# The last feed-forward stage of a stream step: the down product formed by seven quarter products in fifteen of sixteen blocks

### What does this kernel compute?

```python
D_MODEL, SEQ, DEC_SEQ, D_FF = 1024, 1024, 64, 4096
def block_output(x, o_r, o_a, attn_out_norm, w_out, norm2, w_up, w_down):
    o_a = rms_norm(o_a, attn_out_norm)
    h = x + jnp.concatenate([o_r, o_a], axis=-1) @ w_out
    u = rms_norm(h, norm2) @ w_up
    return h + jnp.square(jax.nn.relu(u)) @ w_down
# applied to the prompt (1024 tokens kept) and to the sample (64 tokens)
```

### What does the change do?

The feed-forward stage is written out block by block. The 1088 tokens are cut into two halves of 480 (`H1`, `H2`) and a tail of 128. In the first 15 blocks the down product of the two halves is taken as a 2 x 2 by 2 x 2 block product (output features by hidden features, hidden features by tokens) in Strassen's form with Winograd's sums: seven products of quarters instead of eight. GpSimd forms the sums of the operands (`S1` to `S4`, `T1` to `T4`), and ScalarE, VectorE and GpSimd split them. VectorE adds each of the seven products to a running sum of its own over the 15 blocks (three new tiles, four in `hT`); in block 15 these are put together once, and block 15's own down product is plain. The tail's up and down products are plain in all blocks, in matmuls of 128 columns. The output tiles are eight of 120 tokens and one of 128.

```diff
-                      (("r_low", 4, F32R), ("upper", 8, F32R), ("spare0", 2, F32), ("a_low", 4, F32R), ("spare1", 2, F32))]
+                      (("r_low", 4, F32R), ("upper", 8, F32R), ("spare0", 2, F32), ("a_low", 4, F32R))]
+        for name, shape, dt in (("s2", [P, 512], F32), ("a_hi3", [P, 512], F32R), ("ut_lo", [P, 2, P], F32R),
+                                ("a_lo3", [P, 512], F32R), ("b_lo3", [P, 480], F32R), ("spare", [P, 32], F32)):
+            s[name] = sb(name, shape, dt)
...
+NB = FT // 2
+TAIL, H1, H2 = (64, P), (192, 480), (672, 480)
+HALF = 480
+Y_TILES = [(H1[0] + 120 * e, 120) for e in range(4)] + [(H2[0] + 120 * e, 120) for e in range(4)] + [TAIL]
+class Mlp:
+    UNITS = ((0, H1), (1, H1), None, (0, H2), (1, H2))
+    USES = 35
...
+        self.raw = proj[:, 12:14, 0:D_MODEL]
+        self.A11, self.A12, self.A21, self.A22 = (self.raw[:, h, 512 * m:512 * m + 512] for m in range(2) for h in range(2))
+        self.B11, self.B12, self.B21, self.B22 = u_raw[:, 0], u_raw[:, 1], u_raw[:, 2], s["s2"][:, 0:HALF]
+        self.S2 = s["s2"][:]
+        self.S1, self.S3, self.S4 = self.A22, self.A11, self.A12
+        self.T1, self.T2, self.T3, self.T4 = self.B11, self.B11, self.B12, self.B21
...
+    def use_bank(self, b, k):
+        return self.bank[(self.USES * b + k) % 8]
+    def room(self, eng, b, k):
+        n = self.USES * b + k - 8
+        if n >= 0:
+            b, k = divmod(n, self.USES)
+            if k < 5:
+                eng.wait_ge(self.u_read.sem, self.u_read.n(b, k))
+            else:
+                eng.wait_ge(self.dn_add.sem, self.dn_add.n(b, k - 5))
+    def dn_bank(self, b, d):
+        return self.use_bank(b, d + 5) if b < NB - 1 else self.bank[2 + d % 4]
...
+    def scalar(self, act):
...
+        def unit(b, k):
+            dst = (self.B11, self.B21, self.ut, self.B12, self.B22)[k]
+            src = self.use_bank(b, k)[:, 0:HALF] if k != 2 else self.use_bank(b, k)[:, 0:256].rearrange("p (h c) -> p h c", h=2)
+            act.wait_ge(self.up_full.sem, self.up_full.n(b, k))
+            if b > 0:
+                if k in (0, 2):
+                    act.wait_ge(self.b_lo_dve.sem, self.b_lo_dve.n(b - 1, 4 if k == 0 else 2))
+                else:
+                    act.wait_ge(self.b_lo_pool.sem, self.b_lo_pool.n(b - 1, {1: 0, 3: 1, 4: 2}[k]))
+            if k == 0 and b > 0:
+                act.wait_ge(self.combined.sem, self.combined.n(b - 1, 6))
+            if k == 4 and b < NB - 1:
+                act.wait_ge(self.combined.sem, self.combined.n(b, 2))
+                act.wait_ge(self.a_lo_dve.sem, self.a_lo_dve.n(b, 3))
+            act.activation(dst, src, ACT.Relu).then_inc(self.u_read.sem, 1)
+            act.wait_ge(self.u_read.sem, self.u_read.n(b, k))
+            act.activation(dst, dst, ACT.Square).then_inc(self.u_sq.sem, 1)
+            if k < 2 or b == NB - 1 and k != 2:
+                act.wait_ge(self.u_sq.sem, self.u_sq.n(b, k))
...
+        for b in range(NB - 1):
+            a_upper(b, 0, self.A11, 0)
+            a_upper(b, 1, self.A12, 1)
+            unit(b, 0)
+            b_upper(b, 0, self.B11)
+            a_upper(b, 3, self.A22, 1)
+            unit(b, 1)
+            b_upper(b, 1, self.B21)
+            act.wait_ge(self.combined.sem, self.combined.n(b, 1))
+            a_upper(b, 2, self.S2, 1)
+            unit(b, 2)
+            tail_upper(b)
+            unit(b, 3)
+            up_upper(b + 1, 0)
+            act.wait_ge(self.combined.sem, self.combined.n(b, 4))
+            b_upper(b, 3, self.T1)
+            unit(b, 4)
+            up_upper(b + 1, 1)
+            act.wait_ge(self.combined.sem, self.combined.n(b, 5))
+            b_upper(b, 2, self.T2)
+            next_upper(b, self.a_hi[0], self.A21, self.a_hi_ok, 3)
+            act.wait_ge(self.combined.sem, self.combined.n(b, 6))
+            next_upper(b, self.b_hi[0], self.T4, self.b_hi_ok, 3)
+            act.wait_ge(self.combined.sem, self.combined.n(b, 3))
+            next_upper(b, self.a_hi[1], self.S1, self.a_hi_ok, 8)
+            act.wait_ge(self.combined.sem, self.combined.n(b, 7))
+            next_upper(b, self.b_hi[1], self.T3, self.b_hi_ok, 8)
+            next_upper(b, self.a_hi[2], self.S3, self.a_hi_ok, 12)
+            next_upper(b, self.b_hi[2], self.B22, self.b_hi_ok, 12)
+            next_upper(b, self.a_hi[3], self.S4, self.a_hi_ok, 17)
...
+    def vector(self, dve):
+        a1, a5, a6 = (self.sums[:, e] for e in range(3))
+        a2, a3 = self.columns(hT, 0, 4, H1), self.columns(hT, 0, 4, H2)
+        a4, a7 = self.columns(hT, 4, 4, H1), self.columns(hT, 4, 4, H2)
...
+        def add(b, d, dst):
+            for m in range(4):
+                src = self.dn_bank(b, d + m)[:, 0:HALF]
+                dve.wait_ge(self.dn_full.sem, self.dn_full.n(b, d + m))
+                if b == 0 and d in (0, 9, 18):
+                    dve.tensor_copy(dst[:, m], src).then_inc(self.dn_add.sem, 1)
+                else:
+                    dve.tensor_tensor(dst[:, m], dst[:, m], src, ALU.add).then_inc(self.dn_add.sem, 1)
+        def fold(n, dst, src):
+            dve.wait_ge(self.fold_dve.sem, self.fold_dve.n(n - 1))
+            dve.tensor_tensor(dst, dst, src, ALU.add).then_inc(self.fold_dve.sem, 1)
...
+        for b in range(NB - 1):
+            if b > 0:
+                up_lower(b, 1)
+            a_lower(b, 0, self.A11, 0)
+            a_lower(b, 1, self.A12, 1)
+            b_lower(b, 0, self.B11, 0)
+            a_lower(b, 3, self.A22, 2)
+            b_lower(b, 1, self.B21, 1)
+            a_lower(b, 2, self.S2, 3)
+            tail_lower(b)
+            up_lower(b + 1, 0)
+            b_lower(b, 3, self.T1, 3)
+            add(b, 0, a1)
+            b_lower(b, 2, self.T2, 4)
+            add_tail(b, 4, 0)
+            add(b, 5, a2)
+            add(b, 9, a6)
+            add(b, 13, a4)
+            add_tail(b, 17, 4)
+            add(b, 18, a5)
+            add(b, 22, a7)
+            add(b, 26, a3)
+        b = NB - 1
+        up_lower(b, 1)
+        dve.wait_ge(self.dn_add.sem, self.dn_add.n(b - 1, 29))
+        a_lower(b, 0, self.A11, 0)
+        a_lower(b, 1, self.A12, 1)
+        fold(1, a2, a1)
+        fold(2, a6, a1)
+        b_lower(b, 0, self.B11, 0)
+        fold(3, a7, a6)
+        a_lower(b, 2, self.A21, 2)
+        a_lower(b, 3, self.A22, 3)
+        fold(4, a4, a7)
+        b_lower(b, 1, self.B21, 1)
+        tail_lower(b)
+        fold(5, a7, a5)
+        b_lower(b, 2, self.B12, 3)
+        dve.wait_ge(self.fold_dve.sem, self.fold_dve.n(5))
+        dve.wait_ge(self.fold_pool.sem, self.fold_pool.n(1))
+        b_lower(b, 3, self.B22, 4)
...
+    def gpsimd(self, pool):
...
+        for b in range(NB - 1):
+            for h in range(2):
+                pool.wait_ge(self.raw_in[h].sem, self.raw_in[h].n(b, 15))
+            pool.wait_ge(self.a_lo_dve.sem, self.a_lo_dve.n(b, 0))
+            combine(self.S3, self.A11, self.A21, ALU.subtract, self.combined)
+            pool.wait_ge(self.combined.sem, self.combined.n(b, 0))
+            combine(self.S2, self.A22, self.S3, ALU.subtract, self.combined)
+            pool.wait_ge(self.combined.sem, self.combined.n(b, 1))
+            pool.wait_ge(self.a_lo_dve.sem, self.a_lo_dve.n(b, 1))
+            combine(self.S4, self.A12, self.S2, ALU.subtract, self.combined)
+            pool.wait_ge(self.a_lo_dve.sem, self.a_lo_dve.n(b, 2))
+            combine(self.S1, self.A21, self.A22, ALU.add, self.combined)
+            pool.wait_ge(self.u_sq.sem, self.u_sq.n(b, 3))
+            pool.wait_ge(self.b_lo_dve.sem, self.b_lo_dve.n(b, 0))
+            combine(self.T1, self.B12, self.B11, ALU.subtract, self.combined)
+            pool.wait_ge(self.combined.sem, self.combined.n(b, 4))
+            pool.wait_ge(self.b_lo_dve.sem, self.b_lo_dve.n(b, 3))
+            pool.wait_ge(self.u_sq.sem, self.u_sq.n(b, 4))
+            combine(self.T2, self.B22, self.T1, ALU.subtract, self.combined)
+            pool.wait_ge(self.combined.sem, self.combined.n(b, 5))
+            pool.wait_ge(self.b_lo_dve.sem, self.b_lo_dve.n(b, 1))
+            combine(self.T4, self.B21, self.T2, ALU.subtract, self.combined)
+            combine(self.T3, self.B22, self.B12, ALU.subtract, self.combined)
+            a_lower(b, 0, self.A21, 4)
+            b_lower(b, 0, self.T4, 5)
+            a_lower(b, 1, self.S1, 5)
+            b_lower(b, 1, self.T3, 6)
+            a_lower(b, 2, self.S3, 6)
+            b_lower(b, 2, self.B22, 7)
+            a_lower(b, 3, self.S4, 7)
+        a3, a5, a6 = self.columns(self.hT, 0, 4, H2), self.sums[:, 1], self.sums[:, 2]
+        pool.wait_ge(self.fold_dve.sem, self.fold_dve.n(2))
+        combine(a3, a3, a6, ALU.add, self.fold_pool)
+        pool.wait_ge(self.fold_pool.sem, self.fold_pool.n(0))
+        combine(a3, a3, a5, ALU.add, self.fold_pool)
+    def tensor(self, pe):
...
+        def a_op(slot, m):
+            return self.a_hi[slot][:, P * m:P * m + P], self.a_lo[slot][:, P * m:P * m + P]
```

(192 more changed lines are left out.)

184 lines of the change are left out of this document (added).

### Where does the old version spend its time?

The page is one execution under the profiler, slowest core; times in us unless marked ns, Lnnn a source line. Parts: engine busy times, 40 slices in busy tenths (PEclk is TensorE's granted clock), DMA queues, the critical chain, the costliest instruction groups (busy, mean ns, idle before and its releaser), DMA issues. The chain is left out here.

```text
span 1555.5 us, 37588 instructions
## 1 busy us (share of the span) xinstructions
PE 1476.7 (95%) x15784; PEld 1408.8 (91%) x15784; DVE 722.2 (46%) x1216; ACT 589.2 (38%) x1231; POOL 150.6 (10%) x177
## 2 busy tenths in 40 slices
PE   6999999589999989989999999999999999999998
PEld 5999999577777777779999999999999999999998
DVE  6123333566666666543453444434443334444344
ACT  7442211256666666543342222332222332223321
POOL 3000000222333232132100000000000000000000
PEclk8999999799999999999999999999999999999999
DMA  7111110100000000321021110101111111101003
GB/s 191 36 49 41 45 49 13 35 3 4 4 3 4 4 17 18 85 74 65 18 83 54 55 54 27 54 27 54 54 34 47 33 48 54 54 27 54 27 0 116
DMA packets 82203, 66.67 MB, mean 43 GB/s; under 512 B 14625, under 2 KB 74187, under 8 KB 82091
## 3 DMA queue, kind: packets, MB, share of 16 engines
q1 hardware_dynamic: 80187, 64.44, 14.0%
q10 hardware_dynamic: 1840, 0.53, 0.2%
q0 software_dynamic: 64, 0.03, 0.0%
HBM read 59.60 MB, written 5.44 MB: 42 GB/s over the span
## 5 line engine op out<-in xcount | busy, mean ns | idle before, releaser
L106 PE MATMUL bank<-upper,w_first 128*128 128x384 f32 (+1 forms) x840 | 276.2, 329 | 4.3 <-DVE a_low L2052 2.9
L108 PE MATMUL bank<-upper,w_first 128*128 128x384 f32 (+1 forms) x840 | 274.5, 327 | 0.0
L2247 DVE TENSOR_TENSOR hT<-hT,bank 128x384 f32<-128x384 f32 (+1 forms) x384 | 198.4, 530 | 122.3 <-PE bank L108 119.8
L106 PE MATMUL bank<-u_hi,dw_hi 128*128 128x384 f32 (+1 forms) x768 | 250.7, 326 | 0.0
L108 PE MATMUL bank<-u_hi,dw_lo 128*128 128x384 f32 (+1 forms) x768 | 250.4, 326 | 0.0
L107 PE MATMUL bank<-u_lo,dw_hi 128*128 128x384 f32 (+1 forms) x768 | 250.3, 326 | 0.0
L2240 DVE TENSOR_TENSOR u_lo<-xn,u_hi 128x320 fp32r<-128x320 f32 (+1 forms) x96 | 51.5, 537 | 294.2 <-ACT u_hi L2202 294.2
L106 PEld LDWEIGHTS bank<-upper,w_first 128*128 128x128 f32 x840 | 158.2, 188 | 5.7 <-DVE a_low L2052 3.2
L106 PE MATMUL bank<-x_hi,w_hi 128*128 128x384 f32 (+1 forms) x480 | 160.4, 334 | 0.3 <-DVE x_lo L336 0.3
L107 PE MATMUL bank<-x_lo,w_hi 128*128 128x384 f32 (+1 forms) x480 | 158.6, 330 | 0.0
L108 PE MATMUL bank<-x_hi,w_lo 128*128 128x384 f32 (+1 forms) x480 | 158.5, 330 | 0.0
(11 more groups left out here) (294 smaller groups left out, 2566.2 us busy)
## 6 DMA issues: line engine op xcount, KB each, us to landing
w_stage<-in_w_up SPq DMA_DIRECT2D x32, 512.0 KB, 4.5
proj<-in_w_down SPq DMA_DIRECT2D x32, 512.0 KB, 4.0
proj<-in_x SPq DMA_DIRECT2D x18, 512.0 KB, 5.4
w_stage<-in_w_in SPq DMA_DIRECT2D x16, 512.0 KB, 3.8
w_stage<-in_w_in SPq DMA_DIRECT2D x8, 256.0 KB, 4.1
out_y_prompt<-w_stage SPq DMA_DIRECT2D x4, 512.0 KB, 2.6
w_stage<-in_w_out SPq DMA_DIRECT2D x6, 256.0 KB, 3.2
w_stage<-in_w_out SPq DMA_DIRECT2D x12, 128.0 KB, 3.4
```

The costliest lines, as they stand in the source:

```text
L106: pe.matmul(out, hi, x_hi, start=first, stop=False)
L108: return pe.matmul(out, lo, x_hi, start=False, stop=last)
L2247: dve.tensor_tensor(hT[:, m, c:c + n], hT[:, m, c:c + n], bank[dn_bank(b, j)][:, 0:n], ALU.add).then_inc(dn_add.sem, 1)
```

### How fast was the old version?

| what | value |
| --- | --- |
| median of 3 runs | 1555.69 us (1551.27 to 1557.95) |
| span of the profiled execution | 1555.5 us |
| PE busy | 1476.7 us (95%), 15784 matmuls |
| PE weight load (PEld) busy | 1408.8 us (91%) |
| DVE, ACT, POOL busy | 722.2, 589.2, 150.6 us |
| from 900 to 1500 us: PE busy | 100% of every stretch |
| granted TensorE clock from 900 to 1500 us | 1.00 |

### What did the forecast say?

TensorE was taken to bound the stage: 38.4 us of wide matmuls plus 10.5 of tails make a 48.9 us block, adding 22 us over 15 blocks, and the last block 4 more. Predicted 1582 us, range 1555 to 1604.

### What happened to the run time?

The edit cost 2.4% of the run time.

The changed kernel takes 1592.23 us (median of 4 runs, 1591.18 to 1593.84) against 1554.56 us before: ratio 1.0242, 95% interval 1.0228 to 1.0256, so some 38 us slower. The prediction said 1582 us, range 1555 to 1604.

The account below looks back on a forecast made before the run.

Parts of the forecast that it names:

- TensorE's matmul distances bound the stage: Feed-forward stage: TensorE is busy without a gap, so a block costs its matmuls from start to start, 47.4 us before.
- The load of a tail: 128-column tail matmuls: each needs its own weight load, estimated 0.109 us per tail, 10.5 us per block; break-even 0.092 us.
- two loads after idle time: Evidence for the tail's price: after idle time the next weight load starts 0.10 us later.
- eight transposes: Evidence for the tail's price: eight loads of transposes take 0.97 us, put at 0.111 us apart.
- the sums on GpSimd and VectorE's adds would stay hidden: Beside TensorE: 28 adds at 0.66 us need 18.5 us within 23 us of down product; GpSimd's sums ready before their product.
- The other side: Tails: loads hide behind them, 0.067 us each, block 44.8 us, about 1517 us; chance 0.16, in full or in part.
- The block was put at 48.9 us: Strassen block: 38.4 us of 480-column matmuls plus 10.5 us of tails, 1.5 us more than before, 22 us over 15 blocks.
- The distance for 480 columns: Wide up and down matmuls: pitches of 320 and 384 columns, 0.0267 us apart for 64 columns, put 480 at 0.213 us.
- the last block with the end: Plain last block: 192 wide and 96 tail matmuls take 51.4 us, 4 more.

### Why was the prediction right, and where it was short?

**The main cause.** The change made the kernel 38 us slower (1554.56 to 1592.23 us) because it cut 128 of the 1088 tokens off as a tail, and each narrow matmul of the tail costs a full weight load. A block now holds 96 matmuls of 128 columns, 0.1117 us apart. Widened to 224 columns they stayed 0.1117 us apart and the kernel took 1592.55 us; with half of the weight columns loaded and the same 128 columns streamed they fell to 0.060 us and the kernel to 1518.1 us (half of the tail's output features left out). So the load is paid, not the columns. Per block: 47.42 us before, 49.90 with the change, and 45.12 with the change and half the load. The Trainium skill, "TensorE: Matmul & The Clock Gate", section "LDWEIGHTS (loading the stationary operand)", makes the time of a load a matter of its columns, by a formula that gives 107 ns for 128; 0.1117 us for 128 and 0.060 us or less for 64 agree with it.

**Where it sits.** In the up part, which the Strassen form does not touch: 23.72 us per block before, 26.33 us after. With the up product alone put back to groups of 320, 384 and 384 columns the kernel took 1550.84 us, 0.3% below the kernel before, and the up part 23.67 us. The seven products did remove one product of eight, 12 matmuls of 0.217 us or 2.6 us per block, but the down part's own 48 tails at 0.1117 us took it back: 23.70 us before, 23.57 after. The saving was real and spent inside the same part.

**Step by step.** That TensorE's matmul distances bound the stage, with no gap to fill, held: no wait of TensorE in blocks 1 to 14, before or after. The load of a tail was estimated at 0.109 us from two loads after idle time (0.10 us) and from eight transposes (0.111 us); 0.1117 was measured. That the transposes came so close was luck, for their distance does not follow the weight columns that are loaded. The kernel before also turns a tile of 64 tokens, with 64 weight columns, and its eight transposes take as long as eight with 128:

```profile
1527.60 1.04 PE L2330 MATMUL bank<-ident,hT 128*64 128x128 f32 x8
...
1529.53 1.03 PE L2330 MATMUL bank<-ident,hT 128*128 128x128 f32 x8
```

Only the two loads, 0.10 us apart, bore on the price of a tail. That the sums on GpSimd and VectorE's adds would stay hidden held: an add of 480 columns took 0.65 us against 0.66 estimated, GpSimd was busy 78 of 200 us, and neither made TensorE wait. The other side, tails at 0.067 us hidden behind their columns and a kernel at 1517 us, did not come; the run with half the load shows that a kernel without the full load comes at about that time (1518.1 us), with tails at 0.060 us and wide matmuls slower than assumed, two misses that cancel.

**The term that was too small.** Forecast was 26 us, measured 38. The block was put at 48.9 us and took 49.90. The distance for 480 columns was drawn as a straight line through 320 columns (0.1467 us) and 384 (0.1733) to 0.213; measured were 0.217 in most of the block and 0.220 in the second half of the up part. With 132 matmuls at 0.2167 and 48 at 0.220 that is 39.2 us instead of 38.4; the tails add 10.7 instead of 10.5. Together 1.0 us per block, 14 us over blocks 1 to 14. The ends of the stage took some of it back: block 0 with what is ahead of it was forecast 1.5 us longer and became 3.5 us shorter, 2.2 of them because a wait of TensorE for VectorE's split in block 0 (2.9 us) and a stretch at the lower clock behind it are gone; the last block with the end was forecast 4 us longer and became 5.2. That is 14 - 5 + 1.2, 10 us above the forecast in the profiled executions, whose spans differ by 36.4 us, and 12 in the medians. GpSimd's sums are not what makes the wide matmuls slower than the line: in the last block the 54 matmuls of 480 columns that open the down part took 11.70 us, 0.217 each, while GpSimd was idle. What does is open.

### What carries over to other kernels?

Count a stream of matmuls by the larger of two times, streaming of its columns and load of its weights: here 128 x 128 weights cost 0.1117 us, as much as at least 224 columns, so a tail of 128 pays for columns that it does not have, every time. Before saving a product by a clever scheme, price the leftovers that the scheme's tile sizes create, in all stages that share the tiling, also those that it was not meant for. And where TensorE shows no gap, read the distance between starts: a falling busy share of the weight loads can go with a stream that is bound by them.

### What was not expected of the hardware?

- 224 columns cost the same 0.1117 us as 128.
- Transposes start 0.109 us apart with 64 weight columns as with 128, while the fp32r matmuls of the tail came down from 0.1117 to 0.060 us with 64.
- The distance is not one line in the columns: 0.1467 (320), 0.1733 (384), but 0.217 for 480, 0.003 us above the line through the first two.
- The same shape took 0.217 us on tokens of the first half and 0.220 us on the second half of the up part, in the steady blocks and the last one, while block 0 had 0.218 there; the cause was not tried.
- The Trainium skill's page "TensorE: Matmul & The Clock Gate", section "Back-to-back issue gap", gives about 81 ns for a stream at 128 columns. For the fp32r operands here 0.1117 us was measured, and the measurement decides.
